# Building the expert dispatch of a two-layer mixture-of-experts trunk with one-hot matmuls in place of scattered token ids

**Profile.** One profiled execution on the slowest core, in us unless ns is written; L12 is line 12 of the kernel. 1 busy time (PEld: TensorE's weight loads), 2 busy tenths in 40 slices (PEclk: granted clock), 3 DMA queues, 4 the chain that ended last, 5 costly groups with the idle time before them and its releaser, 6 DMA issues.

```text
span 1831.5 us, 19916 instructions
## 1 busy us (share of the span) xinstructions
PE 1482.6 (81%) x7817; PEld 985.3 (54%) x7817; DVE 702.7 (38%) x1366; ACT 421.3 (23%) x923; POOL 148.7 (8%) x180
## 2 busy tenths in 40 slices
PE   2999995999897749989199999779989963999960
PEld 2767673666575624444077676556667752444420
DVE  3532644674312312222444246267531231222216
ACT  2221103454202102212133121244330020222210
POOL 1000000200000030000210000020000003000002
PEclk8989976899899569999599898588988965999985
DMA  8211012301150138997532010211125103799934
GB/s 268 58 47 36 25 30 47 124 2 58 59 183 0 53 104 299 340 340 225 176 64 58 24 36 24 54 66 58 33 84 172 35 1 100 253 346 334 311 122 169
DMA packets 191820, 220.65 MB, mean 120 GB/s; under 512 B 48797, under 2 KB 164998, under 8 KB 189542
## 3 DMA queue, kind: packets, MB, share of 16 engines
q1 hardware_dynamic: 173830, 152.11, 27.3%
q0 software_dynamic: 13136, 49.86, 7.8%
q10 hardware_dynamic: 4752, 17.30, 2.4%
HBM read 187.35 MB, written 31.85 MB: 120 GB/s over the span
## 4 chain that ended last, share of the span: by engine, by line
PE 66%; DMA 13%; DVE 8%; issue 4%; ACT 3%; SPq 2%; POOL 2%; DVEq 1%; ACTq 0%; PEldq 0%; POOLq 0%
PE ps L474 14%; DMA over<-in_moe_w_up 9%; PE ps L940 8%; PE ps L431 8%; PE ps L892 7%; PE ps L956 3%; PE ps L752 3%; PE ps L675 2%; PE ps L796 2%; SPq L2095 2%; PE ps L904 2%; PE ps L852 2%; PE ps L607 2%; DMA y_rows<-over 1%; PE ps L819 1%
## 5 line engine op out<-in xcount | busy, mean ns | idle before, releaser
L1021 ACT ACTIVATE over<-ps 128x512 f32<-128x512 f32 (+10 forms) x378 | 179.7, 502 | 531.8 <-PE ps L474 159.1
L474 PE MATMUL ps<-xT,wslot 128*128 128x296 f32 x960 | 257.2, 427 | 0.0
L940 PE MATMUL ps<-over 128*128 128x512 f32 x512 | 234.8, 613 | 25.2 <-DMA over<-in_moe_w_up 23.5
L431 PE MATMUL ps<-const,over 128*128 128x128 f32 (+3 forms) x1036 | 162.8, 296 | 103.2 <-DMA over<-x_rows,fetch 57.4
L474 PEld LDWEIGHTS ps<-xT,wslot 128*128 128x128 f32 x960 | 187.0, 198 | 58.8 <-issue 7.5
L431 PEld LDWEIGHTS ps<-const,over 128*128 128x128 f32 (+3 forms) x1036 | 125.0, 145 | 153.2 <-DMA over<-x_rows,fetch 57.6
L940 PEld LDWEIGHTS ps<-over 128*128 128x128 f32 x512 | 97.6, 196 | 142.5 <-issue 114.1
L1364 DVE COPY over<-ps 128x512 f32<-128x512 f32 (+6 forms) x172 | 87.8, 523 | 128.0 <-PE ps L474 67.2
L1906 DVE TENSOR_SCALAR over<-over 128x256 f32<-128x256 f32 x33 | 9.7, 294 | 327.5 <-ACT over L1307 302.4
L892 PE MATMUL ps<-mix,wslot 128*128 128x296 f32 x512 | 131.4, 420 | 1.5 <-PEq L384 1.5
L892 PEld LDWEIGHTS ps<-mix,wslot 128*128 128x128 f32 x512 | 99.3, 194 | 32.9 <-issue 2.0
(11 more groups left out here) (363 smaller groups left out, 1919.6 us busy)
## 6 DMA issues: line engine op xcount, KB each, us to landing
over<-in_moe_w_gate SPq DMA_DIRECT2D x33, 1024.0 KB, 9.7
over<-in_moe_w_up SPq DMA_DIRECT2D x33, 1024.0 KB, 12.2
over<-in_moe_w_down SPq DMA_DIRECT2D x33, 1024.0 KB, 6.1
y_rows<-over ACTq DMA_DIRECT2D x33, 512.0 KB, 7.1
wslot<-in_w_in SPq DMA_DIRECT2D x30, 512.0 KB, 4.0
wslot<-in_w_out SPq DMA_DIRECT2D x16, 512.0 KB, 3.6
y_rows<-over SPq DMA_DIRECT2D x1, 4608.0 KB, 13.5
x_rows<-zT SPq DMA_DIRECT2D x2, 2048.0 KB, 6.9
```

What stands on the lines that cost most here:

```text
L431: return nc.tensor.transpose(out, in_, ident[0:n, 0:n])
L474: i = mm(b[:, 0:HALF], wslot[:, u % NSLOT, k, :], xT[:, k, SH[h]], start=(k == 0), stop=(k == KD - 1))
L940: i = mm(b, xgT[:, e % 2, k, :], wgu[:, e % 2, k, :], start=(k == 0), stop=(k == KD - 1))
L1021: rel(f_(dst, src, ACT.Copy), key, "A")
```

**Timings so far.**

| | before |
|---|---|
| time, median of 3 runs | 1829.84 us (1828.97 to 1832.54) |
| the profiled execution's own time | 1833.37 us |
| its span in the profile | 1831.5 us |
| PE (TensorE) busy | 1482.6 us, 81% |
| DVE (VectorE) busy | 702.7 us, 38% |
| ACT (ScalarE) busy | 421.3 us, 23% |
| POOL (GpSimd) busy | 148.7 us, 8% |
| DMA, mean over the span | 120 GB/s |
| chain that ended last | PE 66%, DMA 13%, DVE 8%, issue 4%, ACT 3% |

**Reference program.**

```python
...
def moe(x, router_w, router_bias, w_gate, w_up, w_down):
    B, T, D = x.shape
    xt = x.reshape(-1, D)
    scores = jax.nn.sigmoid((xt @ router_w).astype(jnp.float32))
    sel = (scores + router_bias.astype(jnp.float32)).reshape(-1, N_GROUPS, E_PER_GROUP)
    g = jnp.argmax(lax.top_k(sel, TOP_K)[0].sum(-1), axis=-1)
    gmask = jnp.arange(N_GROUPS)[None, :] == g[:, None]
    masked = jnp.where(gmask[:, :, None], sel, -jnp.inf).reshape(-1, N_EXPERTS)
    _, idx = lax.top_k(masked, TOP_K)
    gate = jnp.take_along_axis(scores, idx, axis=-1)
    gate = gate / gate.sum(-1, keepdims=True)
    w = (jax.nn.one_hot(idx, N_EXPERTS, dtype=jnp.float32) * gate[..., None]).sum(1)
    hg = jnp.einsum('nd,edf->nef', xt, w_gate)
    hu = jnp.einsum('nd,edf->nef', xt, w_up)
    hh = jax.nn.silu(hg) * hu * w[:, :, None].astype(x.dtype)
    return jnp.einsum('nef,efd->nd', hh, w_down).reshape(B, T, D)

def trunk(x, pos, lead, chunk, past_fn, layer_w, norm_w, moe_w, router):
    ln1_g, ln1_b, ln2_g, ln2_b = norm_w
    states = []
    for l in range(DEPTH):
        past = None if past_fn is None else past_fn(l)
        y, st = mixer_block(x, pos, lead, chunk, tuple(a[l] for a in layer_w), past)
        x = layer_norm(ALPHA * x + y, ln1_g[l], ln1_b[l])
        x = layer_norm(ALPHA * x + moe(x, router[0], router[1], *(a[l] for a in moe_w)), ln2_g[l], ln2_b[l])
        states.append(st)
    return x, tuple(jnp.stack(s) for s in zip(*states))
...
```

**Modification.**

- VectorE chooses the experts by comparing each score with the four of its group and counting how many beat it, over all groups at once, instead of by repeated first maxima; the group's score is the maximum of its six pair sums.
- The ranks come from 8 matmuls, several token tiles at a time through broadcast operands, instead of 20.
- The list of tokens is no longer scattered to DRAM and read back. VectorE splits each slot into a tile and a row, makes for each of 10 pairs (choice, token tile) a one-hot of the row scaled by the token's number (`hot`) and a one-hot of the tile (`in_tile`); 10 matmuls add them up in PSUM, and one copy makes `fetch`.
- ScalarE copies all ten banks of turned rows; VectorE copied five of them. The two writes to `x_rows` wait apart.
- The gates and the number of overflow tiles are worked out behind the list, not ahead of it. `slot_token`, its clearing and the constants of the old way are gone.

```diff
@@ -114,16 +114,16 @@
-    put("tile_no", np.repeat(np.arange(NOVER)[None, :], P, 0))
+    put("iota", np.repeat(np.arange(P)[None, :], P, 0))
+    k4 = np.arange(4)
+    put("earlier4", np.repeat((k4[None, :, None] > k4[None, None, :]), P, 0))
+    put("reset4", np.repeat((np.arange(4 * TT)[None, :] % 4 != 0), P, 0))
-    put("rank16", np.repeat(E - np.arange(E)[None, :], P, 0))
-    put("rank4", np.repeat(4 - np.arange(4)[None, :], P, 0))
...
@@ -317,20 +317,29 @@
+        lists = Area(0)
+        lists.n = moe.n - 2 * D - 2 * D
+        beats, ties = lists.get(4 * TT, 4, 4), lists.get(4 * TT, 4, 4)
+        reach, in_tile = lists.get(2, TT, NTILE + 1), lists.get(2, TT, NTILE)
+        prod, below = lists.get(2, TT, E), lists.get(E, TT - 1)
+        row12, pairs = lists.get(2, TT), lists.get(TT, 4, 6)
+        beaten = lists.get(TT, 4, 4)
+        hot = xgT.rearrange("p a k n -> p (a k n)")[:, 0:2 * TT * P].rearrange("p (x t n) -> p x t n", x=2, t=TT)
...
-        slot_token = nc.dram_tensor("slot_token", [NTILE * P, 1], I32, kind="Internal").ap()
...
@@ -907,20 +915,27 @@
                 for t in range(TT):
                     q = rows_of(t)
                     for x in range(2):
-                        b = group(("xt", l, t, x), "DA"[x])
+                        b = group(("xt", l, t, x), "A")
                         for k in range(4):
                             i = tr(b[0:q, k * P:(k + 1) * P], xT[:, 4 * x + k, t * P:t * P + q], P)
                         done(i)
 
                 wait("onehots", l + 1)
                 b = group(("rank", l), "D")
+                mm(b[:, 0:4 * E], cst("before"), r4[:, 0:4, :], start=True, stop=False)
+                mm(b[:, 4 * E:TT * E], cst("before")[0:LAST, :], r4[0:LAST, 4, :], start=False, stop=False)
+                mm(b[:, TT * E:(TT + 1) * E], ones, r4[:, 0, :], start=False, stop=False)
+                mm(b[:, E:TT * E], ones, r4[:, 0:1, :].to_broadcast([P, 4, E]), start=False, stop=False)
+                for t in range(1, 4):
+                    mm(b[:, (t + 1) * E:(TT + 1) * E], ones, r4[:, t:t + 1, :].to_broadcast([P, TT - t, E]), start=False, stop=False)
+                done(mm(b[:, TT * E:(TT + 1) * E], ones[0:LAST, :], r4[0:LAST, 4, :], start=False, stop=True))
+
+                wait("rows_hot", l + 1)
+                b = group(("tokens", l), "D")
                 for t in range(TT):
-                    o = b[:, t * E:(t + 1) * E]
-                    i = mm(o, cst("before"), r4[:, t, :], start=True, stop=(t == 0))
-                    for u in range(t):
-                        i = mm(o, ones, r4[:, u, :], start=False, stop=(u == t - 1))
-                for t in range(TT):
-                    i = mm(b[:, TT * E:(TT + 1) * E], ones, r4[:, t, :], start=(t == 0), stop=(t == TT - 1))
+                    r = rows_of(t)
+                    for x in range(2):
+                        i = mm(b[:, 0:NTILE], hot[0:r, x, t, :], in_tile[0:r, x, t, :], start=(t + x == 0), stop=(t == TT - 1 and x == 1))
                 done(i)
 
                 def turn(e):
@@ -1293,8 +1308,10 @@
                 act.drain().then_inc(S("logits_exp"), 1)
                 for t in range(TT):
                     q = rows_of(t)
-                    copy(("xt", l, t, 1), tok(t, q, slice(512, D)), bank(("xt", l, t, 1))[0:q, :])
-                act.drain().then_inc(S("xt_half"), 1)
+                    for x in range(2):
+                        copy(("xt", l, t, x), tok(t, q, slice(512 * x, 512 * x + 512)), bank(("xt", l, t, x))[0:q, :])
+                    if t >= 3:
+                        act.drain().then_inc(S("x_rows_turned"), 1)
...
@@ -1793,82 +1808,49 @@
                 tt(sel, sc, rbias[:, :].unsqueeze(1).to_broadcast([P, TT, E]), ALU.add)
                 dve.drain()
                 se = sel.rearrange("p t (g e) -> p t g e", e=4)
-                hi1, lo1, hi2, lo2, ta, tb = g4
-                e_ = [se[:, :, :, k] for k in range(4)]
-                tt(hi1, e_[0], e_[1], ALU.max)
-                tt(lo1, e_[0], e_[1], ALU.min)
-                tt(hi2, e_[2], e_[3], ALU.max)
-                tt(lo2, e_[2], e_[3], ALU.min)
-                dve.drain()
...
-                def first_max(x, mx_, out, rank, n):
-
-                    v.tensor_reduce(mx_, x, AX.X, ALU.max)
-                    dve.drain()
-                    tt(out, x, mx_.unsqueeze(2).to_broadcast([P, TT, n]), ALU.is_equal)
-                    dve.drain()
-                    tt(out, out, cst(rank).unsqueeze(1).to_broadcast([P, TT, n]), ALU.mult)
-                    dve.drain()
-                    v.tensor_reduce(mx_, out, AX.X, ALU.max)
-                    dve.drain()
-                    tt(out, out, mx_.unsqueeze(2).to_broadcast([P, TT, n]), ALU.is_equal)
-                    dve.drain()
-                first_max(hi1, g1[0], lo1, "rank4", 4)
...
-                first_max(r3, g1[1], r1, "rank16", E)
-                stt(r3, r1, 2 * NEG, r3, ALU.mult, ALU.add)
-                dve.drain()
...
-                tt(r2, r2, vld, ALU.mult)
-                dve.drain()
-                tt(r4, r1, r2, ALU.add)
-                sig("onehots")
-                for t in range(TT):
-                    q = rows_of(t)
-                    copy(("xt", l, t, 0), tok(t, q, slice(0, 512)), bank(("xt", l, t, 0))[0:q, :])
-                sig("xt_other_half")
+                tt(pairs[:, :, :, 0:2], se[:, :, :, 0:4:2], se[:, :, :, 1:4:2], ALU.add)
+                tt(pairs[:, :, :, 2:4], se[:, :, :, 0:2], se[:, :, :, 2:4], ALU.add)
+                tt(pairs[:, :, :, 4], se[:, :, :, 0], se[:, :, :, 3], ALU.add)
+                tt(pairs[:, :, :, 5], se[:, :, :, 1], se[:, :, :, 2], ALU.add)
+                dve.drain()
+                v.tensor_reduce(gs, pairs, AX.X, ALU.max)
+                sg4 = sel.rearrange("p t (g e) -> p (t g) e", e=4)
+                other = sg4.unsqueeze(2).to_broadcast([P, 4 * TT, 4, 4])
+                own = sg4.unsqueeze(3).to_broadcast([P, 4 * TT, 4, 4])
+                tt(ties, other, own, ALU.is_ge)
+                dve.drain()
+                v.tensor_reduce(gmax, gs, AX.X, ALU.max)
+                tt(beats, other, own, ALU.is_gt)
+                dve.drain()
+                tt(gf, gs, gmax.unsqueeze(2).to_broadcast([P, TT, 4]), ALU.is_equal)
+                tt(ties.rearrange("p g a b -> p g (a b)"), ties.rearrange("p g a b -> p g (a b)"),
+                   cst("earlier4").unsqueeze(1).to_broadcast([P, 4 * TT, 16]), ALU.mult)
+                dve.drain()
+                v.tensor_tensor_scan(gn.rearrange("p t g -> p (t g)"), cst("reset4"), gf.rearrange("p t g -> p (t g)"), 0.0, ALU.mult, ALU.add)
+                tt(beats, beats, ties, ALU.max)
+                dve.drain()
+                stt(gf, gn, 1.0, gf, ALU.is_equal, ALU.mult)
+                v.tensor_reduce(beaten.rearrange("p t g e -> p (t g) e"), beats, AX.X, ALU.add)
+                dve.drain()
+                rank_ = beaten.rearrange("p t g e -> p (t g) e")
+                g_of = gf.rearrange("p t g -> p (t g)").unsqueeze(2).to_broadcast([P, 4 * TT, 4])
+                flat4 = lambda a: a.rearrange("p t (g e) -> p (t g) e", e=4)
+                stt(flat4(r4), rank_, 2.0, g_of, ALU.is_lt, ALU.mult)
+                dve.drain().then_inc(S("onehots"), 1)
+                for x in range(2):
+                    stt(flat4(r12[:, x]), rank_, float(x), g_of, ALU.is_equal, ALU.mult)
 
                 key = ("rank", l)
                 full(dve, key)
                 rk = bank(key)[:, 0:TT * E].rearrange("p (t e) -> p t e", e=E)
                 tot = bank(key)[:, TT * E:(TT + 1) * E]
-                ts_(ov, tot, float(P), None, ALU.is_gt)
-                dve.drain()
-                for k in range(2, -(-T // P)):
-                    stt(ov, tot, float(P * k), ov, ALU.is_gt, ALU.add)
-                    dve.drain()
+                stt(below, tot.unsqueeze(2).to_broadcast([P, E, TT - 1]), 1.0 / P,
+                    cst("iota")[:, 1:TT].unsqueeze(1).to_broadcast([P, E, TT - 1]), ALU.mult, ALU.is_gt)
+                ts_(r3, rk, float(P), None, ALU.is_ge)
+                dve.drain()
+                v.tensor_reduce(ov, below, AX.X, ALU.add)
+                dve.drain()
                 v.tensor_tensor_scan(ovi, ones[:, 0:E], ov, 0.0, ALU.mult, ALU.add)
-                ts_(r3, rk, float(P), None, ALU.is_ge)
                 dve.drain()
                 tt(ob, ovi, ov, ALU.subtract)
                 dve.drain()
@@ -1876,27 +1858,50 @@
                 dve.drain()
                 tt(r3, r3, ob.unsqueeze(1).to_broadcast([P, TT, E]), ALU.mult)
                 dve.drain()
+                tt(r3, r3, cst("expert_slot").unsqueeze(1).to_broadcast([P, TT, E]), ALU.add)
+                dve.drain()
                 rel(tt(r3, rk, r3, ALU.add), key, "D")
                 dve.drain()
-                tt(r3, r3, cst("expert_slot").unsqueeze(1).to_broadcast([P, TT, E]), ALU.add)
-                dve.drain()
```

(138 more changed lines are left out.)

**Outcome.** The edit saved 2.4% of the run time.

The changed kernel takes 1786.87 us (median of 4 runs, 1784.86 to 1789.62) against 1831.19 us before (4 runs, 1828.97 to 1838.34): 44.3 us less, a ratio of 0.9757 with a 95% interval of 0.9731 to 0.9783. The span in the profile went from 1831.5 to 1784.4 us, 47.1 us less. TensorE's busy time stayed (1482.6 and 1481.1 us), while POOL's share of the chain that ended last went from 2% to 0 and DMA's from 13% to 12%: mostly waiting was removed.

The account below looks back on a forecast made before the run. Bound by a serial chain, 47 us from logits to first gather a layer; 8.4 + 3.7 + 7 + 4.6 + 1 = 24.7 us instead, 22 us less a layer, 44 in all, giving 1786 us (1777 to 1797).

Parts of the forecast that it names:

- The chain moves the end: Logits to first gather, both layers: the expert loop moves as a whole, so what the chain saves the end saves, twice.
- five terms: End of logits to first gather, each layer: 8.4 + 3.7 + 7 + 4.6 + 1 = 24.7 us against 47.
- The turning: TensorE's 40 blocks after the logits: without the 6.03 us wait for a VectorE copy, ends after about 8.4 us.
- VectorE's choice: Choice of experts after the logits: estimated at 6 us, ready before TensorE has turned the rows.
- the ranks: After the turned rows, TensorE: 8 float32 matmuls, each two instructions at 0.23 us, take 3.7 us.
- VectorE's steps to the one-hots: On VectorE ahead of the list: some 25 instructions of up to 260 elements a partition, estimated at 7 us.
- the list matmuls: TensorE after the one-hots: ten matmuls, 20 x 0.23 = 4.6 us.
- the handover: End of the chain before the gather: the copy and handover to GpSimd take about 1 us.
- the first two terms: Start of the chain after the logits: 8.4 us until the rows are turned, then 3.7 us for 8 rank matmuls.
- The rows' write to DRAM does not set the gather: Before the first gather: the rows' write to DRAM should land ahead of the list; no size given.
- The way to a kernel no faster than before: Dispatch chain: costlier VectorE operands and ScalarE copies, list no sooner: 47 us again, 1833 us; chances 0.03 within 0.2%, 0.02 slower.

**Why the prediction was right, and where its terms were off.**

| kernel | the two stretches, us | sum | time, us | time less sum |
|---|---|---|---|---|
| before | 47.1, 46.9 | 94.0 | 1831.2 | 1737.2 |
| the whole change (changed kernel) | 22.1, 22.0 | 44.0 | 1786.9 | 1742.8 |
| changed, old list through DRAM put back | 32.7, 33.3 | 66.0 | 1808.5 | 1742.5 |
| changed, five copies given back to VectorE | 22.9, 23.2 | 46.0 | 1782.6 | 1736.6 |
| changed, 20 rank matmuls put back | 24.7, 24.7 | 49.4 | 1790.4 | 1741.0 |
| changed, old choice of experts put back | 27.3, 26.9 | 54.1 | 1795.2 | 1741.0 |
| changed, choice, copies and 20 rank matmuls put back: the new list alone | 35.7, 35.4 | 71.1 | 1818.8 | 1747.7 |
| changed, old choice and copies put back | 30.6, 30.2 | 60.8 | 1804.0 | 1743.2 |

A stretch is the time from the end of the router's logits to the first gather of expert rows, in the first and in the second layer, from one profile of each kernel; the times are medians of 4 runs. Beside the runs with one part put back the kernel before took 1833.1 us, and beside the last two 1833.7 us, in place of 1831.2, so 2 us between two times of the table can come from that. The granted clock is given as a share of 2.4 GHz; its two levels are 0.50 and 1.00, and a value between them is the mean of a stretch. The turning is TensorE's transposing of the 592 rows in 40 blocks, which are copied out of PSUM in ten banks.

**The main cause.** The kernel became 44 us faster because the serial stretch between the logits and the first gather of expert rows shrank from 47 to 22 us in each of the two layers, and the expert loop behind it, which starts with that gather, moved as a whole: from the first gather to the second layer's logits it was 820.6 us before and 818.9 us after, from the second gather to the end 287.5 and 287.8 us. With only the old list put back the stretches grew by 22.0 us together and the time by 21.6 us.

**Which parts made it.** The way of the list through DRAM (ten scatters issued 1.3 us apart, then a read back of 5.6 us) was worth 22 us of the 50. Looked at from the other end, the kernel with only the new list has stretches 23.0 us shorter than before (71.1 against 94.0). The other three parts were worth 27.0 us when undone together (71.1 against 44.0), and 2.0 + 5.4 + 10.1 = 17.5 us when undone singly; with the list that is 49.0 of the 50.0 us. The difference comes from a stop of TensorE that needs two of them at once: if the choice is late and the bank that TensorE waits for is copied by VectorE behind that choice, TensorE stands 5.6 us, and its granted clock is 0.50 while the last blocks are turned and the ranks are made. Take away either half and less is lost: with the early choice the stop is 1 us, and with the copies on ScalarE it comes behind the turning, 4.0 us long, and the ranks still run at 0.75 of the clock in the mean. With the choice and the copies put back, 4.7 us of the difference are there (16.8 us against 12.1 for the two singly); the rest comes with the 20 rank matmuls, which cost 10.2 us more behind that stop and 5.4 us where the clock is 1.00.

**The chain moves the end: right in the main, and one for one only within the scatter of the rest.** The prediction said that what the stretches save the end saves. In seven of the eight kernels the time less the stretches lies within 6.6 us (1736.6 to 1743.2), comparable to what code ahead of the dispatch differs by: the first layer's logits begin between 594.1 and 602.6 us over the eight profiles. The exception is the kernel with the new list alone (1747.7): its stretches are 23.0 us shorter than before, and its time is only 12.4 us shorter. In its profile the part behind the second gather took 299.2 us, against 285.6 to 290.5 us in the other seven. Twice there the chain waited 14.6 and 14.4 us for an expert's weights, where most of these waits are about 12 us, and the gate and up matmuls behind them took 10.0 us at a granted clock of 0.71 in place of 7.1 us. Why this came in that kernel stays open.

**The size: right in the sum, by two misses that met, which was luck.** The prediction added the stretch up from five terms to 24.7 us a layer, and it is 22.0. The turning was put at 8.4 us, and the ranks begin 6.9 us after the logits, as VectorE's choice, put at 6 us, was ready after 6.3; the ranks were put at 3.7 us and take 1.9; VectorE's steps to the one-hots were put at 7 us and take 7.7; the list matmuls (4.6, measured 4.5) and the handover (1.0 both) were right. The step that failed is the price of TensorE's work in the first two terms: 0.23 us for an instruction and 1.93 us for the last 8 blocks were read from a stretch in which the granted clock was 0.50, after a stop of 6.03 us that the change itself takes away. With the stop gone a rank instruction takes 0.12 us: with only the 20 rank matmuls put back they took 4.6 us at 1.00, against 8.55 us at 0.50 before. For the list matmuls the same price was right, since TensorE stands 7.75 us ahead of them and they run at 0.50. So the stretches gave 50.0 us and not the 44 of the forecast, and the end came down by 44.3: 5.7 us less. Of these, 2.9 us lie between the two profiled executions, whose spans are 47.1 us apart: the first layer's logits began 4.4 us later, the way from the first gather to the second layer's logits took 1.7 us less, and that behind the second gather 0.3 us more. The other 2.8 us are the distance of those two executions from the medians. Whether any of this is due to the change (the changed kernel loads a wider table of constants) stays open; in the other runs, with the same table or a slightly wider one, the first layer's logits begin on both sides of the 597.4 us of before.

**The rows' write to DRAM does not set the gather: right.** The prediction had the rows' write land ahead of the list. In the second layer it was issued at 1481.57 and 1482.76 us and took some 7 us, so it had landed by 1490 us; the gather went at 1496.62 us, 1.0 us after the start of the copy that ended the list.

**The way to a kernel no faster than before did not open.** The prediction's condition for it was that VectorE's longer operands and ScalarE's ten copies cost far more than the profile of the kernel before said. An operation on 320 elements a partition took 0.48 us, and the copies by ScalarE took 0.60 us each beside the turning.

The Trainium skill, on the page "TensorE: Matmul & The Clock Gate" in the section on the HAM clock gate, has the engine at the lower of two clocks by default and lets activity release it; the traces agree, with 0.50 behind stops of 5.6 and 7.75 us and 1.00 behind the unbroken turning, though not for the router's matmuls, which kept TensorE busy for 16 us at 0.50 throughout. The same page of the Trainium skill, in the section on the PE-mode transpose, says that the full clock doesn't engage for transposes; here, with float32 blocks, the measurement decides otherwise: with the five copies given back to VectorE the last 8 transposes ran in 1.07 us at a granted clock of 1.00, against 1.93 us at 0.50 in the kernel before.

The Trainium skill's page "DMA: Bandwidth & Descriptors", in its section on the anatomy of one DMA on the GpSimd path, gives a transfer a fixed cost of about 2.0 us however small it is; with the old list put back the traces show more than that, 2.8 us to landing for a scatter of at most 128 numbers and 5.3 us for the read back of 12.5 KB.

**What to carry to other kernels.**

A small table that is scattered to DRAM and read back costs issue after issue and two landings in a row: here 20.3 us a layer from the slots to the first gather in the kernel before, against 9.9 us with one-hots and a few matmuls. On a chain in which every later stage waits for the table such a delay reaches the end: with the old list put back 22.0 us in the stretches became 21.6 us in the time. When parts of a change are priced one at a time, look for a wait that needs two of them: here undoing the choice, the copies and the rank matmuls singly gave 17.5 us and together 27.0. Before a TensorE instruction is priced from a row, read the granted clock of that row's stretch, and ask whether the change removes the stop ahead of it: the rank instructions took 0.21 us at 0.50 behind a stop of 6.03 us and 0.12 us at 1.00 without it.

**What was not expected of the hardware.**

- The router's matmuls kept TensorE busy for 16 us at a granted clock of 0.50 (1.2 GHz); it rose during the transposes behind them (0.62 in their mean) and was 1.00 (2.4 GHz) while the ranks were made.
- Behind a stop of TensorE of 1.0 us the clock was still 1.00; behind one of 4.0 us it was 0.75 in the mean of the ranks; behind stops of 5.6, 6.03 and 7.75 us it was 0.50.
- GpSimd issued the small scatters no faster than one in 1.3 us, 0.9 to 1.0 us of work and 0.3 us between them.
